# Two expert layers' last projections in banks of their own, constant matmuls taken out, and weight casts between two square roots

### What is the reference?

```python
for i in range(DEPTH_2):
    if i % 2 == 0:
        ...
    else:
        mix = stick_breaking_attention(x @ sb_w_qkv[j]) @ sb_w_out[j]
    x = layer_norm(DEEPNORM_ALPHA * x + mix, ln_mix_g[i], ln_mix_b[i])
    ple = (p[i] @ ple_w_proj[i]) * jax.nn.sigmoid(x @ ple_w_gate[i])
    ffn = grouped_moe(x, router_w, router_bias, moe_w1[i], moe_w3[i], moe_w2[i])
    x = layer_norm(DEEPNORM_ALPHA * x + ffn + ple, ln_ffn_g[i], ln_ffn_b[i])

def grouped_moe(x, router_w, router_bias, w1, w3, w2):
    ...
    h = jax.nn.silu(jnp.einsum('td,edf->etf', xt, w1)) * jnp.einsum('td,edf->etf', xt, w3)
    h = h * gates.T[:, :, None].astype(h.dtype)
    y = jnp.einsum('etf,efd->td', h, w2)
```

### Which lines change?

Both second projections of the last pair get banks of their own, 5 and 6, so neither waits for bank 4 to be read. The spread of pair 6, half 1, moves from ahead of the last `turn` to between the two last projections. The wait for the expert sum and the three constant matmuls ahead of layer 1's first transposes go; the two constant matmuls between its tiles stay. In layer 0's last norm ScalarE casts the first two value blocks between its two square roots, where it cast four behind the second one; VectorE makes one low part behind the norm instead of two. The other casts and low parts follow in the attention's own program.

```diff
--- before.py
+++ after.py
@@ -1437,11 +1437,13 @@
             e.dma_start(GB[:, 0:1024], a["ln_g"][i].partition_broadcast(128)).then_inc(l_g, 16)
             e.dma_start(GB[:, 1024:2048], a["ln_b"][i].partition_broadcast(128)).then_inc(l_b, 16)
 
-        def act_norm(e, i):
+        def act_norm(e, i, beside=None):
             for t in range(2):
                 r = rstd[:, t:t + 1]
                 e.wait_ge(*variance.at(i, t))
                 e.activation(r, r, ACT.Sqrt).then_inc(*deviation.mark(i, t))
+                if t == 0 and beside:
+                    beside()
 
         def dve_norm(e, c, i, add):
             def then(s):
@@ -1859,7 +1861,7 @@
         slots = [Slots(i) for i in range(2)]
 
         def down_bank(p, h):
-            return banks[5 if p == 7 and h else 4]
+            return banks[5 + h if p == 7 else 4]
 
         def experts(p):
             return 2 * p, 2 * p + 1
@@ -1897,13 +1899,14 @@
 
             def down(p, h):
                 D = down_bank(p, h)
-                if h and p < 7:
-                    e.wait_ge(*s.y_low.at(p, 0))
-                elif h:
-                    e.wait_ge(*s.mul.at(7, 0))
+                if h:
+                    if p < 7:
+                        e.wait_ge(*s.y_low.at(p, 0))
                 else:
                     e.wait_ge(*s.h_kept.at(p, 1))
-                    if p:
+                    if p == 7:
+                        e.wait_ge(*s.mul.at(7, 1))
+                    elif p:
                         e.wait_ge(*s.y_low.at(p - 1, 1))
                     else:
                         e.wait_ge(*s.gate_kept.at())
@@ -1959,7 +1962,7 @@
                         up(p, n, 0)
                     if p == 0 and n == 0:
                         turn_places()
-                    if n == 0 and p >= 2:
+                    if n == 0 and 2 <= p < 8:
                         spread(p - 2, 1)
                     if n == 1 and 1 <= p < 8:
                         spread(p - 1, 0)
@@ -1975,6 +1978,8 @@
                         gather(p + 1, n)
                     if p >= 1:
                         down(p - 1, n)
+                    if p == 8 and n == 0:
+                        spread(6, 1)
             spread(7, 0)
             spread(7, 1)
 
@@ -2212,8 +2217,6 @@
             pe_ssm(e)
             for i in range(2):
                 if i:
-                    e.wait_ge(*x_new.at(("moe", 0), 0))
-                    idle(3)
                     pe_turn(e, "stick", X3, normed_x(1), lambda: idle(2, banks[0]))
                     pe_stick(e)
                 pe_ple_proj(e, i)
@@ -2264,9 +2267,7 @@
                     act_slots(e, c, slots[i])
                 with e.Else():
                     act_dense(e, c, dense[i])
-                act_norm(e, 2 * i + 1)
-                if i == 0:
-                    act_split(e, c, index[("sb_v", 0), 0] + SPLIT - 1)
+                act_norm(e, 2 * i + 1, None if i else lambda: act_split(e, c, index[("sb_v", 0), 1]))
 
         def dve_program(e, c):
             def add(key, name, last, scale_x, scale_acc):
@@ -2306,7 +2307,7 @@
                     dve_dense(e, c, dense[i])
                 dve_norm(e, c, 2 * i + 1, dve_moe_add(e, i))
                 if i == 0:
-                    dve_split(e, c, index[("sb_v", 0), 0] + 1)
+                    dve_split(e, c, index[("sb_v", 0), 0])
 
         def pool_program(e, c):
             pool_mix(e, c)
```

### What does the profiler show before the change?

The page is one execution under the profiler, slowest core; times in us unless marked ns, Lnnn a source line. Parts: engine busy times, 40 slices in busy tenths (PEclk is TensorE's granted clock), DMA queues, the critical chain, the costliest instruction groups (busy, mean ns, idle before and its releaser), DMA issues.

```text
span 1349.4 us, 18504 instructions
## 1 busy us (share of the span) xinstructions
PE 1276.4 (95%) x7912; PEld 928.2 (69%) x7912; DVE 617.1 (46%) x808; ACT 470.1 (35%) x636; POOL 205.7 (15%) x207
## 2 busy tenths in 40 slices
PE   7999999997999999999899999997999899999995
PEld 6999998875799999888674444434898765444432
DVE  6744446845476765566731111117466651111114
ACT  5544444654355444325410111014576420001111
POOL 0000000500199993020000000000033000000000
PEclk9999999998999999999999999998999999999998
DMA  9555554540445555424599999995523389999992
GB/s 387 189 187 181 181 181 144 188 156 1 141 168 181 182 183 187 176 88 162 201 375 391 421 421 422 421 421 230 182 102 126 125 320 391 423 421 421 422 420 111
DMA packets 47750, 338.33 MB, mean 251 GB/s; under 512 B 5296, under 2 KB 5296, under 8 KB 7728
## 3 DMA queue, kind: packets, MB, share of 16 engines
q1 hardware_dynamic: 45936, 330.53, 63.8%
q10 hardware_dynamic: 1728, 6.55, 1.3%
HBM read 336.02 MB, written 1.05 MB: 250 GB/s over the span
## 4 chain that ended last, share of the span: by engine, by line
PE 87%; DVE 8%; ACT 2%; issue 1%; DMA 1%; SPq 0%; ACTq 0%; DVEq 0%
PE pb L178 86%; DVE halves L307 1%; ACT halves L299 1%; DVE SM L1455 1%; DMA ring<-in_ffn_w 1%; DVE Xs L1466 1%; PE pb L1895 1%; DVE Xs L403 0%; DVE Xs L405 0%; DVE XN L340 0%; DVE Xs L1461 0%; PE pb L721 0%; DVE p L1634 0%; DVE slots_y L2034 0%; ACT slots_y L2000 0%
## 5 line engine op out<-in xcount | busy, mean ns | idle before, releaser
L307 DVE TENSOR_TENSOR halves<-ring,halves 128x2048 fp32r<-128x2048 f32 (+1 forms) x122 | 285.5, 2354 | 149.4 <-ACT halves L299 149.2
L178 PE MATMUL pb<-XTh,halves 128*128 128x256 f32 x1856 | 338.8, 284 | 6.3 <-DVE XTl L392 4.4
L178 PEld LDWEIGHTS pb<-XTh,halves 128*128 128x128 f32 x1856 | 291.4, 192 | 8.6 <-issue 4.1
L178 PE MATMUL pb<-XTl,halves 128*128 128x256 f32 x928 | 262.7, 283 | 0.0
L299 ACT CAST halves<-ring 128x2048 fp32r<-128x2048 f32 (+1 forms) x122 | 227.3, 1874 | 92.2 <-PE pb L178 88.3
L178 PE MATMUL pb<-ring,gather 128*64 128x512 f32 x832 | 189.3, 597 | 3.2 <-DVE gather L2030 1.7
L178 PEld LDWEIGHTS pb<-XTl,halves 128*128 128x128 f32 x928 | 178.0, 192 | 0.9
L178 PE MATMUL pb<-halves,XTh 128*128 128x512 f32 x512 | 159.2, 392 | 5.9 <-DVE halves L307 3.1
L178 PEld LDWEIGHTS pb<-ring,gather 128*64 128x64 f32 x832 | 57.4, 137 | 108.8 <-issue 104.6
L2026 DVE TENSOR_TENSOR slots_h<-slots_silu,pb 128x256 f32<-128x256 f32 x32 | 13.5, 421 | 228.8 <-ACT slots_silu L1988 228.8
L178 PEld LDWEIGHTS pb<-halves,XTh 128*128 128x128 f32 x512 | 95.1, 188 | 26.9 <-DVE halves L307 3.9
(11 more groups left out here) (347 smaller groups left out, 1405.2 us busy)
## 6 DMA issues: line engine op xcount, KB each, us to landing
ring<-in_moe_w SPq DMA_DIRECT2D x144, 1024.0 KB, 13.7
ring<-in_ffn_w SPq DMA_DIRECT2D x66, 1024.0 KB, 5.0
extra<-in_moe_w SPq DMA_DIRECT2D x48, 1024.0 KB, 15.1
ring<-in_w_tok SPq DMA_DIRECT2D x10, 1024.0 KB, 5.0
ring<-in_ple_gate SPq DMA_DIRECT2D x8, 1024.0 KB, 4.9
ring<-in_w_out SPq DMA_DIRECT2D x4, 1024.0 KB, 4.9
ring<-in_ab_out SPq DMA_DIRECT2D x4, 1024.0 KB, 4.9
ring<-in_sb_v SPq DMA_DIRECT2D x4, 1024.0 KB, 22.9
```

What stands on the lines that cost most here:

```text
L178: return e.matmul(out, l, r, start=start, stop=stop, **kw)
L307: e.tensor_tensor(l, raw_of(n), h.bitcast(F32), ALU.subtract).then_inc(*low.mark(n))
```

### How fast was the old version?

| what | value |
|---|---|
| time, median of 3 runs | 1352.94 us (1351.41 to 1355.1) |
| profiled execution: its own time | 1351.21 us |
| profiled execution: span | 1349.4 us |
| TensorE (PE) busy | 1276.4 us, 95% of the span |
| VectorE (DVE) / ScalarE (ACT) busy | 617.1 us (46%) / 470.1 us (35%) |
| mean granted TensorE clock | 0.981 |
| chain that ended last | PE 87%, DVE 8%, ACT 2%, issue 1% |
| one XTl piece behind the norm, in that chain | 0.61 us of VectorE |
| last square root of layer 0 on ScalarE | starts at 928.20 us, 0.20 us |

### What was expected?

TensorE was taken as 95% busy, so only its standing still or useless work could give time. The experts' end (2.3 us) and layer 1's start (3.1 us) sum to 5.4 us, giving 1347.5 us, range 1345.0 to 1351.0.

### What happened to the run time?

About level: a run takes 0.34% less time than it did.

The change makes the kernel faster: the ratio of its time to that of before is 0.9966, with a 95% interval of 0.9955 to 0.9978. On the 1352.94 us measured first this is 4.6 us (3.0 to 6.1 us). The medians of 22 runs each on the same chips are 1349.49 us (1346.29 to 1354.01) after and 1355.12 us (1349.85 to 1360.3) before; they lie 5.6 us apart, inside the same interval. The profiled execution took 1348.06 us, with a span of 1346.1 us.

The account below looks back on a forecast made before the run.

Parts of the forecast that it names:

- the start of layer 1: From layer 0's last norm to the first value projection: VectorE becomes the last engine, and the projection starts 3.1 us earlier.
- The end of the experts: Last pair's transposes and projections, in both layers: transposing before the spread gains 1.1 to 1.2 us each, 2.3 us together.
- Two of the forecast's three terms: At the experts' end: the copy still queues behind activation and norm loads; the last two projections start 2.1 us earlier.
- the third term: At the experts' end: the spread now stands between the last two projections and takes about 1.0 us.
- The clock: At the value projections: the low level makes 5.3 us of full-speed matmuls take twice as long; time stays at 1352.8 us.

### Why was the prediction right?

The forecast was 1347.5 us, 5.4 us faster, with 1345.0 to 1351.0 as the range. Measured was a ratio of 0.9966 (0.9955 to 0.9978), which is 4.6 us or 1348.3 us on the scale of the 1352.94 us measured first. The gain of 0.34% lies barely above the 0.3% for which it gave a chance of 0.77, and the interval (0.22% to 0.45%) reaches to both sides of it.

**The main cause** is the start of layer 1. From the end of layer 0's last norm to the first value projection it took 6.16 us before and 3.04 us after, 3.12 us of the 4.74 us that the traces give in all. It needs both halves of the change there. With the four casts put back behind the square roots, VectorE's second low part with them, and no constants ahead of the transposes, the distance was 6.16 us again. With the three constants and their wait put back and the casts left between the roots it was 4.66 us. So the casts and the low part come first: without them moved, taking out the constants gives nothing; moving them alone gives 1.50 us, and taking out the constants then another 1.62 us. These are distances of single traces, but in the four traces in which the casts, the low part and the three constants are as after the change, the distance was 3.03 or 3.04 us each time. The run times don't part the two halves: with the constants back the ratio was 0.9965 (0.9947 to 0.9983), with the casts back 0.998 (0.9962 to 0.9999), and both intervals hold the 0.9966 of the kernel after.

**The start of layer 1** was forecast at 3.1 us: VectorE the last engine, with one low part of a weight block, the first low part of the turned tokens (XTl) and a handover to TensorE behind the norm's end. Measured was 3.12 us, and these three took 2.29, 0.61 and 0.14 us. ScalarE's two casts ran from 925.53 to 929.21, done before the second root at 930.36, and TensorE's transposes of the second tile started at 933.12, 0.17 us behind the norm's end at 932.95.

**The end of the experts** was forecast at 1.1 to 1.2 us per layer and gave 0.81: from the last pair's silu to the last spread it took 15.52 us before and 14.71 after, in both layers. The transposes of the last pair no longer wait for a spread. Two of the forecast's three terms held: the copy of the transposed product still queues behind ScalarE's activation and the norm loads, and the last two projections start 2.1 us earlier (last silu to first projection 6.84 us before, 4.73 after). The Trainium skill says the same of the queue, on the page "PSUM — Partial Sum Buffer", in the section "Engine vs sequencer instructions": ScalarE's queue is strictly first in, first out. The trace agrees: the copy's input was there at 910.7, and it started at 911.31, when the second load's issue was over.

**The step that was off** is the third term, the price of the spread that now stands between the two last projections, taken as 1.0 us. From the first projection's start to the last ScalarE activation it took 7.16 us with the projections back to back and 8.45 us with the spread between them: 1.29 us. That is 0.3 us per layer, 0.6 us of the 0.7 us by which the forecast's 5.4 us exceeds the 4.74 us of the traces. With the end of the experts alone put back, the 15.52 us returned in both layers and the start of layer 1 kept its 3.1 us, so the gains add up.

**What the banks do.** The change gave each of the last two projections a bank of its own. The prediction reckoned with the order of spread and transpose alone and put no price on the banks. With bank 4 given back to the last pair's first projection, the end took 14.97 us against 14.71 after and 15.52 before: the order is worth 0.55 us per layer, the bank 0.26.

**The clock** was named as the risk: half-speed matmuls in the value projections, 5.3 us. In the profiled execution of the kernel after, this did not come. The clock was 0.50 from 928 to 933, under the first tile's transposes and the two constants that stayed, and at the upper level from 933 on. That it stayed there was in part chance, since other traces show the loss. With those two constants taken out, the value projections began at half clock, and the stage that they begin took 35.34 us to its next wait instead of 33.58 (ratio 0.9986, 0.9968 to 1.0004), and the mean granted clock was lower over all ten runs than over the 22 after (0.974 against 0.978). With the four casts put back, TensorE stood still for 5.04 us and the same stage took 36.35 us. And with only the bank changed back it took 35.15 us, with the same program ahead of it as after. That the transposes and the two constants must take the slow stretch fits the run without these two; the run with only the bank changed back shows that they don't always suffice. The loss was 1.6 to 2.8 us in these traces, not 5.3. The Trainium skill, "TensorE: Matmul & The Clock Gate", section "What's actually happening", lists two states of the clock, half (1.2 GHz) and full (2.4 GHz). The windows read here agree, with 0.50 and 1.00 wherever they don't straddle a step.

**Left open** is how often the clock falls at the value projections of the kernel after. Two profiled executions without it (after, and with the old end of the experts) and one with it (the bank changed back), with the same program from the norm to the projections, don't give a rate. At 1.6 us a time it can shift the mean gain by 1.6 us at most, and the measured interval is 3.1 us wide. Also open is why the constants started late: in the kernel before 4.2 us after the sum that they wait for was ready, with the constants put back 4.3 us. Without this delay they would by estimate not have held the transposes back.

### What carries over to other kernels?

When an engine's late start is held up by two others in parallel (here TensorE by four casts on ScalarE and by its own warming matmuls), list both bounds behind the event that starts them, since undoing one gives nothing, or only a part, until the other is gone too (0 and 1.50 us of 3.12 here). Work that has its data early belongs into the gap between two waits of its engine, here 3.7 us of casts between two square roots 4.9 us apart. Of warming matmuls, those that run while nothing else is ready cost nothing, and those that hold back ready work do: the three taken out, which had started over 4 us late, gave 1.6 us, while two more taken out cost 1.8 us in the profiled execution.

### What did the runs show of the hardware?

- In all seven traces the clock fell to its low level (1.2 of 2.4 GHz, granted 0.50) while TensorE stood still for 5 us behind layer 0's last spread. How soon it came back differed with the work. With transposes of 2 us, a pause of 3 us, transposes of 2 us and a pause of 1 us the low level lasted until about 940 us, 12 us after the first transposes. With the two constants in the pause of 3 us, in the kernel after, the clock was back by 933, 5 us after the first transposes had started.
- A pause of 1.92 us between the last transposes and the value projections was once followed by the low level (936.98 to 938.90, with only the bank changed back) and once not (932.34 to 934.25, with the old end of the experts), nor was one of 1.83 us in the kernel after.
- A spread of four fp32r matmuls, whose records last 1.2 us, costs 1.29 us when it is put between two float32 projections that ran back to back, while ahead of the transposes the next matmul followed 1.03 us behind its start. What takes the difference was not tried.
- Two DMA issues on ScalarE's queue (0.34 and 0.45 us) ran beside its 0.69 us activation. The next copy started 0.19 us behind the activation's end and 0.04 us behind that of the second issue. How soon it would start without them was not tried.
- TensorE's constants ahead of layer 1 started 4.91 us after its last spread had ended (in the kernel before, put down to "issue"), though the expert sum they waited for was ready about 4.2 us earlier, at 921.48. It happened again with the constants put back (5.02 us). In the kernel after it would be hidden, since the first tile's norm ends only at 927.97, 5.1 us behind the last spread. TensorE's jump over the branch not taken lies there, in a stretch with the DMA at full share until 925; the cause was not tried.
